# Gate-scaled expert outputs in high and low parts, a float32r combine, and earlier freed input slots

**Profile.** The page is one execution under the profiler, slowest core; times in us unless marked ns, Lnnn a source line. Parts: engine busy times, 40 slices in busy tenths (PEclk is TensorE's granted clock), DMA queues, the critical chain, the costliest instruction groups (busy, mean ns, idle before and its releaser), DMA issues.

```text
span 924.1 us, 20461 instructions
## 1 busy us (share of the span) xinstructions
PE 838.9 (91%) x8812; PEld 578.4 (63%) x8812; DVE 422.7 (46%) x905; ACT 327.4 (35%) x730; POOL 138.0 (15%) x140
## 2 busy tenths in 40 slices
PE   5699889997969999999988997999589999999996
PEld 3388646865636666665555984678456666666554
DVE  0448978345412233222244799861652233232225
ACT  2457316243312332222335841451333223332322
POOL 0000110000302222224200002000012223132320
PEclk9699979999979999999997998999699999999998
DMA  9944944959999999999961466464579999999971
GB/s 373 415 142 174 410 188 183 372 183 363 405 415 417 415 414 413 416 411 414 391 242 49 165 262 258 178 252 164 231 279 388 399 415 413 414 415 411 410 289 46
DMA packets 66857, 291.00 MB, mean 315 GB/s; under 512 B 22084, under 2 KB 22564, under 8 KB 40656
## 3 DMA queue, kind: packets, MB, share of 16 engines
q1 hardware_dynamic: 47216, 279.28, 74.9%
q0 software_dynamic: 17728, 9.84, 3.6%
q10 hardware_dynamic: 1824, 0.58, 0.3%
HBM read 376.22 MB, written 1.47 MB: 409 GB/s over the span
## 4 chain that ended last, share of the span: by engine, by line
PE 69%; DMA 12%; DVE 11%; ACT 5%; issue 1%; SPq 1%; ACTq 0%; DVEq 0%
PE bank L1335 16%; PE bank L1366 8%; PE bank L1378 7%; PE bank L1008 6%; PE bank L1244 6%; PE bank L1305 5%; DMA ring<-in_moe_w 5%; PE bank L1346 5%; DMA later<-in_moe_w 3%; DMA ada<-in_ada 3%; DVE acc L1637 2%; PE bank L960 2%; PE bank L1408 1%; DMA ring<-in_win 1%; PE bank L1148 1%
## 5 line engine op out<-in xcount | busy, mean ns | idle before, releaser
L1863 DVE TENSOR_TENSOR hid<-bank,act 128x64 f32<-128x64 f32 x94 | 21.1, 224 | 250.7 <-ACT act L920 250.7
L1378 PE MATMUL bank<-sT,hT 128*128 128x256 f32 (+1 forms) x384 | 102.2, 393 | 0.0
L912 ACT ACTIVATE part<-bank 128x256 f32<-128x256 f32 x94 | 36.0, 383 | 183.1 <-PE bank L1335 182.9
L1335 PE MATMUL bank<-ring,hg 128*32 128x256 f32 x1472 | 90.7, 387 | 10.7 <-DMA ring<-in_moe_w 7.5
L1335 PE MATMUL bank<-later,hg 128*32 128x256 f32 x1536 | 93.4, 384 | 5.5 <-DMA later<-in_moe_w 4.0
L1855 DVE COPY hT<-bank 32x256 f32<-32x256 f32 x188 | 78.1, 415 | 5.8 <-PE bank L1366 2.5
L1346 PEld LDWEIGHTS bank<-cst,part 128*128 128x128 f32 x376 | 49.6, 192 | 38.7 <-ACT part L912 25.9
L1335 PEld LDWEIGHTS bank<-ring,hg 128*32 128x32 f32 x1472 | 44.3, 111 | 46.2 <-issue 12.6
L663 POOL DMA_INDIRECT ring<-in_moe_w,row_up x28 | 28.3, 1010 | 300.2 <-DVE row_down L1800 229.6
L905 ACT ACTIVATE hT<-bank 32x256 f32<-32x256 f32 x188 | 70.7, 376 | 6.6 <-PE bank L1366 3.1
L1335 PEld LDWEIGHTS bank<-later,hg 128*32 128x32 f32 x1536 | 45.4, 110 | 41.2 <-issue 10.0
(11 more groups left out here) (308 smaller groups left out, 1429.7 us busy)
## 6 DMA issues: line engine op xcount, KB each, us to landing
later<-in_moe_w SPq DMA_DIRECT2D x96, 1024.0 KB, 10.9
ring<-in_moe_w SPq DMA_DIRECT2D x96, 1024.0 KB, 11.8
ring<-in_ada SPq DMA_DIRECT2D x40, 1024.0 KB, 8.0
ring<-in_win SPq DMA_DIRECT2D x14, 1024.0 KB, 9.2
ada<-in_ada SPq DMA_DIRECT2D x8, 1024.0 KB, 15.2
ring<-in_wout SPq DMA_DIRECT2D x8, 1024.0 KB, 7.5
ops<-in_ops POOLq DMA_DIRECT2D x2, 1616.5 KB, 13.9
ring<-in_win_ckv SPq DMA_DIRECT2D x2, 768.0 KB, 8.7
```

The lines of the kernel that those rows point to most:

```text
L912: act.activation(part[:, par, :], B[4][:, 0:256], ACT.Copy).then_inc(part_ready.sem, 1)
L1335: ins = pe.matmul(B[4][CAP * c:CAP * c + CAP, 0:256], hg[:, buf, k + c % 2, c0:c0 + CAP], w[c // 2][:, (k + c % 2) * 256:(k + c % 2) * 256 ...
L1378: ins = pe.matmul(B[r][:, j * T:j * T + T], yS[rows, q % 2, (2 * r + j) * P:(2 * r + j + 1) * P], sT[rows, q % 2, :], start=(q == 0 and j ...
```

**Old kernel.**

- time, median of 3 runs: 923.76 us (922.28 to 924.11)
- the profiled execution's own time, and its span: 925.92 us, 924.1 us
- TensorE (PE) busy, and its granted clock: 838.9 us (91%), 0.951
- VectorE (DVE), ScalarE (ACT) busy: 422.7 us, 327.4 us
- chain that ended last: PE 69%, DMA 12%, DVE 11%, ACT 5%
- PE bank L1378 (combine) in that chain: 7%
- DMA ring<-in_win in that chain: 1%
- expert stage of layer 1, 790 to 840 us: PE busy 50.00 of 50, clock 1.00, DMA share 1.02, 414 GB/s
- expert stage of layer 0, 250 to 300 us: PE busy 40.03 of 50, clock 0.86, DMA share 1.02, 417 GB/s

**Reference program.**

```python
hid = jax.nn.silu(jnp.einsum('bnd,edf->bnef', h, p['moe_w1'])) * jnp.einsum('bnd,edf->bnef', h, p['moe_w3'])
return jnp.einsum('bnef,efd->bnd', hid * gate.astype(h.dtype)[..., None], p['moe_w2'])
```

**Modification.**

- The combine's matrix `sT` now holds only ones and zeros. The gate of each slot is summed from the spread rows into `slot_gate`, by a third VectorE instruction in `combine_weights`.
- On leaving PSUM, ScalarE multiplies all four quarters of a tile by the gate and rounds them to float32r (`y_hi`); behind each quarter VectorE computes product minus `y_hi` from the same bank (`y_lo`). The next `down` waits for the last of the low parts.
- `combine` is done for a whole quad at once, in tiles 5, 9, 13 and so on, with one float32r product for the high and one for the low parts.
- A quad's spread comes one quad earlier (the first in tile 1).
- Ring slots of seven input units are freed when VectorE has written the low part, not when TensorE has done the unit.

```diff
@@ -59,7 +59,7 @@
 assert L == 2
 RING = 6
 WOUT_BANKS = (3, 2, 1, 6)
-ACT_STEPS, DVE_STEPS, DVE_FIRST = 5, 99, 3
+ACT_STEPS, DVE_STEPS, DVE_FIRST = 5, 111, 3
 O_UQ, O_UKV, O_CKV, O_S0, O_R, O_RB, O_END = 0, 1536, 2560, 2688, 2944, 3232, 3233
 CKV_COLS = 192
 W1, W3, W2 = range(3)
@@ -121,6 +121,7 @@
 PIECES = 4
 QUAD = 4
 NQ = -(-NT // QUAD)
+SPREAD_AT = {1: 0, **{QUAD * q - 1: q for q in range(1, NQ)}}
 PIECE_AT = {at + j: (chunk, j) for chunk, at in zip(range(1, 6), (2, 6, 14, 22, 28)) for j in range(PIECES)}
 
 
@@ -154,6 +155,9 @@
     if u < 4:
         return WIN_UNITS - 1 + u
     return WIN_UNITS + u if u < 16 else WIN_UNITS + WOUT_UNITS + u
+
+
+COPIED_OUT = {win_at(u): u for u in range(1, WIN_UNITS)}
 
 
 def constants():
@@ -246,6 +250,8 @@
         with ExitStack() as routed:
             tok_hi = sb("tok_hi", [P, NS, KT, P], F32R, routed)
         xn = sb("xn", [P, KT, T])
+        with ExitStack() as combined:
+            y_hi, y_lo = (sb(f"y_{part}", [P, D], F32R, combined) for part in ("hi", "lo"))
         hT = sb("hT", [P, KT, T])
         cst = sb("cst", [P, C_END])
         vecs = sb("vecs", [P, L, R_END])
@@ -333,7 +339,8 @@
         part = sb("part", [P, 2, 2 * P])
         act1 = sb("act1", [P, 2, 2 * CAP])
         hid = sb("hid", [P, 2, 2 * CAP])
-        sT = sb("sT", [P, 2, T])
+        sT = sb("sT", [P, 2, T], F32R)
+        slot_gate = sb("slot_gate", [P, 2])
         placeT = sb("placeT", [NE, 2, T])
         gateT = sb("gateT", [NE, T])
         owners = sb("owners", [NE, 16])
@@ -352,9 +359,8 @@
         spills = sb("spills", [NE, 8])
         nspill = sb("nspill", [NE, 1])
         cumS = sb("cumS", [P, 2 * NE])
-        yS = hT[:, :, :].rearrange("p (a k) t -> p a (k t)", a=2)
         r8 = part[:, :, :].rearrange("p a n -> p (a n)").rearrange("p (b s i j) -> p b s i j", b=4, s=NS, i=EG)
-        owner = sT[:, :, :].rearrange("p a t -> p (a t)").rearrange("p (q e) -> p q e", q=16)
+        owner = s_out[:, :, :, :].rearrange("p d r v -> p (d r v)").rearrange("p (q e) -> p q e", q=16)
         owned = sb("owned", [P, 2, 16])
         rowf = sb("rowf", [P, 3, 16])
         row_up = sb("row_up", [P, 16], U32)
@@ -511,7 +517,7 @@
         hid_ready = signal("hid_ready", NT)
         down_psum = signal("down_psum", NT)
         ys_ready = signal("ys_ready", NT)
-        ya_ready = signal("ya_ready", NT)
+        ya_ready = signal("ya_ready", 4 * NT)
         spread_psum = signal("spread_psum", NQ)
         sT_ready = signal("sT_ready", NQ)
         mixed = signal("mixed", NQ - 1)
@@ -552,7 +558,9 @@
             for l in range(L):
                 def free(g):
 
-                    if g >= RING:
+                    if g - RING in COPIED_OUT:
+                        sp.wait_ge(*winlo_ready.at(l, COPIED_OUT[g - RING]))
+                    elif g >= RING:
                         sp.wait_ge(*unit_done.at(l, g - RING + 1))
                     elif l > 0:
                         w, m = slot_at(g) // 3, slot_at(g) % 3
@@ -898,13 +906,13 @@
                 def evacuate_high(i):
 
                     q, j = i // QUAD, i % QUAD
-                    if j == 0 and q > 1:
-                        act.wait_ge(*mixed.at(l, q - 1))
+                    if j == 0:
+                        act.wait_ge(*sT_ready.at(l, q + 1))
                     act.wait_ge(*down_psum.at(l, i + 1))
-                    for c in (2, 3):
-                        ins = act.activation(yS[CAP * j:CAP * j + CAP, q % 2, c * 256:c * 256 + 256],
-                                             B[5][CAP * c:CAP * c + CAP, 0:256], ACT.Copy)
-                    ins.then_inc(ya_ready.sem, 1)
+                    slots = slice(CAP * j, CAP * j + CAP)
+                    for c in range(4):
+                        act.activation(y_hi[slots, c * 256:c * 256 + 256], B[5][CAP * c:CAP * c + CAP, 0:256],
+                                       ACT.Copy, scale=slot_gate[slots, q % 2:q % 2 + 1]).then_inc(ya_ready.sem, 1)
 
                 for i in range(NT):
                     par = i % 2
@@ -1357,7 +1365,6 @@
                         pe.wait_ge(*spill_down[n % 2].at(l, 32 * (n // 2 + 1)))
                     if i > 0:
                         pe.wait_ge(*ys_ready.at(l, i))
-                        pe.wait_ge(*ya_ready.at(l, i))
                     else:
                         pe.wait_ge(*cum_ready.at(l, 1))
                     pe.wait_ge(*hid_ready.at(l, i + 1))
@@ -1367,19 +1374,19 @@
                                             w[:, m * D + c * 256:m * D + c * 256 + 256], start=(m == 0), stop=(m == 1))
                     ins.then_inc(down_psum.sem, 1)
 
-                def combine(q, r):
+                def combine(q):
 
                     rows, tiles = quad_rows(q), min(QUAD * q + QUAD, NT)
-                    if r == 0:
-                        pe.wait_ge(*ys_ready.at(l, tiles))
-                        pe.wait_ge(*ya_ready.at(l, tiles))
-                        pe.wait_ge(*sT_ready.at(l, q + 1))
-                    for j in range(2):
-                        ins = pe.matmul(B[r][:, j * T:j * T + T], yS[rows, q % 2, (2 * r + j) * P:(2 * r + j + 1) * P], sT[rows, q % 2, :],
-                                        start=(q == 0 and j == 0), stop=False, skip_group_check=True)
-                    if q == NQ - 1:
-                        ins.then_inc(y_psum.sem, 1)
-                    elif r == 3:
+                    pe.wait_ge(*ys_ready.at(l, tiles))
+                    pe.wait_ge(*sT_ready.at(l, q + 1))
+                    for r in range(4):
+                        for j in range(2):
+                            for y in (y_hi, y_lo):
+                                ins = pe.matmul(B[r][:, j * T:j * T + T], y[rows, (2 * r + j) * P:(2 * r + j + 1) * P], sT[rows, q % 2, :],
+                                                start=(q == 0 and j == 0 and y is y_hi), stop=False, skip_group_check=True)
+                        if q == NQ - 1:
+                            ins.then_inc(y_psum.sem, 1)
+                    if q < NQ - 1:
                         ins.then_inc(mixed.sem, 1)
 
                 def places_turned():
@@ -1392,7 +1399,7 @@
 
                 def spills_turned():
 
-                    pe.wait_ge(*placeT_ready.at(l, 1))
+                    pe.wait_ge(*sT_ready.at(l, 1))
                     pe.wait_ge(*over_ready.at(l, 1))
                     for s in range(NS):
                         ins = pe.transpose(B[7][0:NE, s * N:s * N + N], over[:, 2, s, :], ident)
@@ -1400,8 +1407,9 @@
 
                 def spread(q):
 
-                    pe.wait_ge(*placeT_ready.at(l, 2))
-                    pe.wait_ge(*rows_ready.at(l, 1))
+                    pe.wait_ge(*placeT_ready.at(l, 2 if q > 0 else 1))
+                    if q > 0:
+                        pe.wait_ge(*rows_ready.at(l, 1))
                     tiles = ORDER[QUAD * q:QUAD * q + QUAD]
                     for j, (kind, n) in enumerate(tiles):
                         whose = cst[0:NE, C_ID + n:C_ID + n + 1] if kind == MAIN else owners[:, n:n + 1]
@@ -1418,15 +1426,15 @@
                     if i == 0:
                         spill_counts()
                         places_turned()
-                    if i % QUAD == QUAD - 1 or i == NT - 1:
+                    if i % QUAD == 1 and i > QUAD:
+                        combine(i // QUAD - 1)
+                    if i in SPREAD_AT:
                         if before:
                             pe.wait_ge(*piece_copied(*before))
-                        spread(i // QUAD)
+                        spread(SPREAD_AT[i])
                     if i > 0:
                         down(i - 1)
                     turned(i)
-                    if i > QUAD:
-                        combine((i - 1) // QUAD - 1, (i - 1) % QUAD)
                     if i == 1:
                         spills_turned()
                     if i in PIECE_AT:
@@ -1436,13 +1444,11 @@
                             pe.wait_ge(*placeT_ready.at(l, 2))
                         else:
                             pe.wait_ge(*piece_copied(*before))
-                        if i >= QUAD - 1:
-                            pe.wait_ge(*sT_ready.at(l, (i + 1) // QUAD))
+                        pe.wait_ge(*sT_ready.at(l, 1 + max(q for at, q in SPREAD_AT.items() if at <= i)))
                         gathered(chunk, piece, B[7])
                         before = chunk, piece
                 down(NT - 1)
-                for i in range(NT, QUAD * NQ + QUAD + 1):
-                    combine((i - 1) // QUAD - 1, (i - 1) % QUAD)
+                combine(NQ - 1)
 
                 feature_sums(l, 2, B[4])
 
@@ -1819,7 +1825,8 @@
                         dve.wait_ge(*mixed.at(l, q - 1))
                     dve.wait_ge(*spread_psum.at(l, q + 1))
                     link(dve.tensor_scalar(sT[rows, q % 2, :], B[7][rows, 0:T], cst[rows, C_SLOT + q:C_SLOT + q + 1], None, ALU.is_equal))
```

(21 more changed lines are left out.)

**Effect.** The kernel now needs 4.1% more time.

The kernel after the change takes 961.61 us (median of 4 runs, 959.72 to 963.94) against 923.93 us before, a ratio of 1.0411 (95% interval 1.0378 to 1.0443): about 38 us slower, where 10 us faster was forecast.

A forecast was written before the change was run, and what follows sets the result against it. In the expert stage TensorE's work and the transfers (414 GB/s) were both close limits. About -2 us a layer there and -8 us from freed slots made about -12, rounded to -10: 913.5 us, range 902 to 925.

The forecast's parts named there:

- TensorE's combine falls from 3.7 to 1.9 us for a quad: Expert stage, TensorE: float32r products cut a quad's combine from 3.7 to 1.9 us, 43 us for 24 quads.
- The emptying in series: Expert tiles: evacuation by ScalarE then VectorE lets the next down start at 3.2 us, so a plain tile keeps 4.24 us.
- The combine tile was to grow to about 6.1 us: Expert stage: the combine waits for the same evacuation, so its tile grows to about 6.1 us.
- hidden gathers and spreads: Expert stage: only gathers and spreads hide; with the longer combine tiles that makes about -4 us over 47 tiles.
- The first tiles' gate work: Start of each expert stage: the first tile's added gate work takes about 2 us back, leaving -2 us a layer.
- a faster TensorE can win little but the tail of each stage: Expert stage: TensorE's limit and the transfers' stand close together, so a faster TensorE wins little but each stage's tail.
- The earlier slots: Input projection: the last unit's load, waited for 5.86 and 4.83 us, lands earlier; about -8 us for both layers.
- The way named for a slower end: Expert tiles: serial evacuation costs 0.25 us more a tile than reckoned, 94 x 0.25 = 23 us, about 935 us; slower 0.13.

**Why the prediction was wrong.**

The main cause: after the change the down products' one PSUM bank is emptied in series, four high parts on ScalarE and behind each a low part on VectorE, and the whole quad's combine stands behind that wait in TensorE's order, with the next down behind both. From the turning matmuls to the next down 3.57 to 3.63 us pass, of which TensorE idles about 1.1 us in a plain tile; in a combine tile it then works 2.0 us more that, a quarter in each tile, could have filled that time. The combine tile takes 6.63 us instead of 4.23, and layer 1's expert stage 262.6 instead of 235.9 us. Both halves were undone, one at a time. With the bank emptied by both engines side by side, and without low parts, the kernel took 920.3 us and the stage 238.5. With the serial emptying kept and the combine put back to a quarter behind each tile it took 927.7 us and the stage 242.9, against 961.6 and 262.6 for the whole change. With either one alone the stage is 2.6 or 7.0 us longer than before, with the two together 26.7. What a second bank for the down products would give was not tried.

Point by point:

- That TensorE's combine falls from 3.7 to 1.9 us for a quad was nearly right: the 16 products stood in the chain with 2.15 us, 0.12 us apart, and the combine's busy time over the kernel fell from 102.2 to 55.1 us. TensorE's as a whole fell by 17 us only, in part since an up that ends before a wait counts 1.93 us, and one that the next work follows at once 1.75.
- The emptying in series was to let the next down start 3.2 us after the turning matmuls, so that a plain tile keeps its 4.24 us. This is the term that failed, by its size: the down came after 3.57 to 3.63 us, and the plain tile is 4.57 to 4.63 us. A quarter was priced with the copies of before, 0.38 us on ScalarE and 0.43 on VectorE, and took 0.466 and 0.480. In a tile of 3.63 us the low parts start 0.57 us behind the high ones instead of 0.44 (0.09 of that is ScalarE's longer quarter), the four low parts take 1.95 us instead of 1.72, and 0.10 us pass between the last of them and the down, which the sum left out. With the gate left out of ScalarE's part alone, the quarter took 0.375 us, as the plain copy did, and the kernel 949.8 us instead of 961.6: reading the gate there is about a third of the loss. The kernel before showed the price for VectorE: its comparison of 256 elements from PSUM with one value a partition, the first instruction of the combine's weights, took 0.48 us (x count | busy us, mean ns of one | idle before):

```profile
L1821 DVE TENSOR_SCALAR sT<-bank,cst 128x256 f32<-128x256 f32 x22 | 10.6, 484 | 59.0 <-PE bank L1411 59.0
```

- The combine tile was to grow to about 6.1 us, and hidden gathers and spreads were to bring the sum over 47 tiles to -4 us. The mechanism was right, since the combine was seen to wait for the same emptying, but by that longer chain the tile takes 6.63 us. The 11 combine tiles of layer 1 cost 22.5 us more than before, where 6.1 us each would have cost 16.7. The other tiles behind tile 3 gave back 4.3 us, where a sum of -4 then needed some 20: a plain one is 0.33 to 0.39 us longer than reckoned, and a spread behind a gather stayed at 6.24 us. There the spread waits for the copies of the gather's bank, which both engines make behind the longer emptying. In all, layer 1's stage was to be 2 us shorter and came 26.7 longer; of these 28.7 us, 16.4 lie in the tiles without a combine, 5.8 in those with one, 3.3 in tiles 1 to 3 and 3.2 behind the last.
- The first tiles' gate work was to take about 2 us back. It took 5.3 us in layer 1, by the trace alone. The first quad's gates now stand behind the whole routing of the overflow tiles in VectorE's order; no run took this out alone.
- That a faster TensorE can win little but the tail of each stage was half right: it can win little, but the tail grew by 3.2 us in layer 1, where TensorE waits 2.91 and 2.57 us for the last two emptyings. With the bank emptied quickly a plain tile fell to 3.3 us, and TensorE then waited 23 us for weights; at 920.3 us that kernel is no faster than the kernel before with the early slots alone, 920.0 us. Layer 0 lost only 15 us to the change for the same reason: tiles 7 and 8 there, which waited for weights before, took 25.7 us together before and 15.9 after.
- The earlier slots were to give 8 us. The mechanism was right, the size was 5.2 us, by a run of that part alone (ratio 0.9946): the wait of 5.86 us for layer 0's last input unit left the chain, but what followed became bound by TensorE's work, and in the kernel after the two stretches with an input projection got 2.55 and 3.20 us shorter.
- The way named for a slower end, the emptying 0.25 us longer a tile than reckoned, is what happened, with 0.33 to 0.39 us for the plain tile and 0.53 for the combine's. It was given 13 in 100, though the margin that it needed was smaller than what four multiplications take more than four copies and the hand-overs between two engines.

The Trainium skill, "ScalarE: Activation LUTs", in the section "What ACT_TABLE_LOAD costs", puts about 93 ns on each operand that an activation reads as one value a partition. The runs agree: 466 ns with the gate and 375 without, 91 ns.

The page "PSUM — Partial Sum Buffer" of the Trainium skill, in the section "PSUM bank collisions raise a hardware error", says that two engines may not be on the same bank and the same 32 partitions at once, even in different columns, while different quarters of the partitions are free of each other. The trace agrees with the second half: high and low parts ran together, 1.95 us each with 0.57 us between their starts, on different quarters. The first half no run here shows; by it a quarter of the next down's products can't go to the free half of that bank while the same quarter is emptied, and this was not tried.

**What to carry to other kernels.**

When a copy out of PSUM turns into two dependent steps, draw the chain from the engine that fills the bank back to the moment when it may fill it again, and price each step by a row with the same kind of operands (here 0.48 us for a value a partition), not by a plain copy's row, and count the hand-overs. A little work that stands after a wait costs its full time, and the same work placed inside the wait costs little or nothing: here moving the 2 us of a quad's combine from behind the emptying into it, a quarter in each tile, was worth 34 us, 19.7 of them in layer 1. Work taken off an engine gives time only up to the next limit, so read the transfers' rate before counting on it.

**What was not expected of the hardware.**

- ScalarE's activation of a 32x256 quarter from PSUM took 376 ns (float32 out) and 375 ns (float32r out) with a constant scale, and 466 ns (float32r out) with the scale as one value a partition.
- VectorE's quarter took 415 ns as a copy, 475 ns as a multiplication by one value a partition, and 480 ns with a second tensor subtracted; so the second tensor cost next to nothing. The copy wrote float32 and the other two float32r, but the comparison with one value a partition took 484 ns with float32 out and 483 with float32r out.
- At the end of layer 1 the last down's products took 1.94 us behind a wait of 2.91, where a tile's down products took 1.07 at full clock, and behind a further wait of 2.57 us the last combine's products came 0.21 us apart instead of 0.12. From 940 to 948 us the granted clock was 0.50, the 1.2 GHz level; in the kernel before it was 1.00 from 905 to 910 us, where TensorE had waited 0.64 us for its last emptying. The time from the residual to the end grew by 1.4 us.

```profile
939.93 1.94 PE L1373 MATMUL bank<-ring,hid 128*32 128x256 f32 x16 [2.91 <-DVE y_lo L1863]
944.44 0.58 PE L1385 MATMUL bank<-sT,y_hi 96*128 96x256 f32 x1 [2.57 <-DVE y_lo L1863]
```
